# Norm squares summed on VectorE, an earlier first slab split, and a second norm without GpSimd

### What is the reference?

```python
mod = silu(c) @ ada_w + ada_b                       # six vectors of 1024
sh1, sc1, gt1, sh2, sc2, gt2 = split(mod, 6)
h = rms_norm(x, norm1_g) * (1 + sc1) + sh1
q, k, v, g_out, a_lr, u = split(h @ w_in, SPLITS)
o = gated_linear_attention(q, k, v, decay(a_lr))    # a state runs over all tokens
u = conv_branch(u)                                  # width 31, norm, swish, projection
x = x + gt1 * (concat(norm(o) * silu(g_out), u) @ w_out)
h = rms_norm(x, norm2_g) * (1 + sc2) + sh2          # the second norm
z_gate, z_val = split(conv3(h @ w_up), 2)
x = x + gt2 * ((silu(z_gate) * z_val) @ w_down)
return rms_norm(x, final_g)
```

### Which lines change?

In the opening ScalarE and VectorE split the slab of tile 0 after four of the eight key chunks instead of after all eight. VectorE adds the squares of chunks 1 to 4 onto chunk 0, so that `ones` is multiplied with four chunks instead of eight. One chunk of `prefix_ka(1)` follows every second row slab, and the other four chunks stand between the later steps. ScalarE writes the second copy of the bias and splits the slab ("ug", 0) ahead of its last chunk of `h`. The later vectors are loaded behind the last of the row slabs, alpha and wa behind ("ug", 0). In the second norm VectorE multiplies all eight chunks by the reciprocal root, ScalarE applies scale and shift twice (once into `h_hi`, once in place), VectorE takes the remainders, and GpSimd starts its next slab only when seven remainders are done. The two semaphore lists, left out here, change in names only.

```diff
@@ constants @@
 BY_VECTOR = 6
-X2_POOL = (1, 3, 5, 6, 7)
 TAPS_POOL = 4
@@ SyncE: the stream @@
                     load(resid.rearrange("p k t -> p (k t)"), a["xw"], "xw_in")
-                if name == ("x", 0):
+                if name == ("row", 2 * KD - 1):
                     load(vec[:, VEC["later"]:], a["vec"][:, VEC["later"]:], "vec_in")
+                if name == ("ug", 0):
                     load(alpha[:, :], a["alpha"], "alpha_in")
@@ GpSimd: before the slabs of the up-projection @@
                 if s == SLAB["val", 0] + 2:
-
-                    pool.wait_ge(sem["rstd2"], 1)
-                    for k in X2_POOL:
-                        nc.gpsimd.tensor_tensor(hx[:, k, EDGE:OUTW], resid[:, k, HALO:W], rstd_b[:, EDGE:OUTW], ALU.mult)\
-                            .then_inc(sem["x2_pool"], 1)
+                    pool.wait_ge(sem["h2_lo"], KD - 1)
                 if HI[s] == "pool":
@@ TensorE: the opening @@
             prefix_ka(0)
-            for k in range(KD):
-                pe.wait_ge(sem["sqw_done"], k + 1)
-                last = mm(bank(("ownsq", 0))[:, 0:W], ones[:, :], hx[:, k, :], start=(k == 0), stop=(k == KD - 1))
+            for k, done, count in ((5, "sqw_done", 6), (6, "sqw_done", 7), (0, "sqw_sum", 4), (7, "sqw_done", KD)):
+                pe.wait_ge(sem[done], count)
+                last = mm(bank(("ownsq", 0))[:, 0:W], ones[:, :], hx[:, k, :], start=(k == 5), stop=(k == 7))
             last.then_inc(sem["msw_done"], 1)
...
             for k in range(KD):
-                prefix_ka(1, k, k + 1)
                 row_part(KD + k, ps[5], k == 0, k == KD - 1)
+                if k % 2:
+                    prefix_ka(1, k // 2, k // 2 + 1)
             early_turned(1)
+            prefix_ka(1, 4, 5)
             pe.wait_ge(sem["mod_sum"], 2)
...
             last.then_inc(sem["bias_done"], 1)
+            prefix_ka(1, 5, 7)
             pe.wait_ge(sem["bias_ready"], 1)
             mm(ps[5][:, 0:NKA], ones[:, :], bias, start=True, stop=True).then_inc(sem["bias_done"], 1)
+            prefix_ka(1, 7, KD)
 
@@ ScalarE: key chunks @@
             for k in range(KD):
+                if k == 4:
+                    splits(1)
                 A(wk_hi[:, k, :], wk[:, k, :], ACT.Copy, scale=scale1[:, k:k + 1]).then_inc(sem["wk_hi_done"], 1)
@@ ScalarE: h of the window @@
             for k in range(0, KD, 2):
+                if k == 6:
+                    act.wait_ge(sem["bias_done"], 2)
+                    A(bias[:, :], ps[5][:, 0:NKA], ACT.Copy).then_inc(sem["bias_ready"], 1)
+                    splits(SLAB["ug", 0] + 1)
                 if k == 2:
...
                 A(hx[:, k, HALO:W], hx[:, k, HALO:W], ACT.Identity, scale=scale1[:, k:k + 1], bias=mod[:, k:k + 1])                    .then_inc(sem["h_mod"], 1)
-            act.wait_ge(sem["bias_done"], 2)
-            A(bias[:, :], ps[5][:, 0:NKA], ACT.Copy).then_inc(sem["bias_ready"], 1)
-            splits(SLAB["ug", 0] + 1)
 
@@ ScalarE: the second norm @@
             for k in range(KD):
-                act.wait_ge(sem["h2"], k + 1)
-                A(h_hi[:, k, EDGE:OUTW], hx[:, k, EDGE:OUTW], ACT.Copy).then_inc(sem["h2_hi"], 1)
+                act.wait_ge(sem["x2"], k + 1)
+                A(h_hi[:, k, EDGE:OUTW], hx[:, k, EDGE:OUTW], ACT.Identity, scale=scale2[:, k:k + 1], bias=mod[:, 24 + k:25 + k])
+                A(hx[:, k, EDGE:OUTW], hx[:, k, EDGE:OUTW], ACT.Identity, scale=scale2[:, k:k + 1], bias=mod[:, 24 + k:25 + k])\
+                    .then_inc(sem["h2"], 1)
 
@@ VectorE: the opening @@
             for k in range(KD):
+                if k == 4:
+                    splits(1)
                 dve.wait_ge(sem["wk_hi_done"], k + 1)
...
             splits(2)
+            for k in range(1, 5):
+                dve.wait_ge(sem["sqw_done"], k + 1)
+                if k > 1:
+                    dve.wait_ge(sem["sqw_sum"], k - 1)
+                V.tensor_tensor(hx[:, 0, :], hx[:, 0, :], hx[:, k, :], ALU.add).then_inc(sem["sqw_sum"], 1)
             dve.wait_ge(sem["rstdw"], 1)
...
             ins.then_inc(sem["hx_done"], 1)
+            row_sum(1, ps[5][:, 256:264])
             dve.wait_ge(sem["vec_in"], 32)
-            row_sum(1, ps[5][:, 256:264])
             dve.wait_ge(sem["mod_sum"], 2)
@@ VectorE: helpers of the second norm @@
 
-            def modulated(k):
-                if k in X2_POOL:
-                    dve.wait_ge(sem["x2_pool"], X2_POOL.index(k) + 1)
-                else:
-                    dve.wait_ge(sem["x2"], k // 2 + 1)
-                V.tensor_scalar(hx[:, k, EDGE:OUTW], hx[:, k, EDGE:OUTW], scale2[:, k:k + 1], mod[:, 24 + k:25 + k], ALU.mult, ALU.add)\
-                    .then_inc(sem["h2"], 1)
-
             def modulated_lo(k):
-                dve.wait_ge(sem["h2_hi"], k + 1)
+                dve.wait_ge(sem["h2"], k + 1)
                 V.tensor_tensor(h_lo[:, k, EDGE:OUTW], hx[:, k, EDGE:OUTW], h_hi[:, k, EDGE:OUTW].bitcast(F32), ALU.subtract)\
@@ VectorE: the second norm @@
                 .then_inc(sem["edge"], 1)
-            modulated(0)
+            normed(1)
             dve.wait_ge(sem["edge"], 1)
             V.tensor_tensor(ends, ends, scale_in[:, :].unsqueeze(2).broadcast_to(each), ALU.mult).then_inc(sem["edge"], 1)
-            modulated(1)
+            normed(2)
             dve.wait_ge(sem["edge"], 2)
...
             V.tensor_copy(h_hi[:, :, 0:EDGE], ends).then_inc(sem["edge"], 1)
+            normed(3)
             dve.wait_ge(sem["edge"], 4)
             V.tensor_tensor(h_lo[:, :, 0:EDGE], ends, h_hi[:, :, 0:EDGE].bitcast(F32), ALU.subtract).then_inc(sem["edge"], 1)
-            modulated_lo(1)
-            normed(2)
-            modulated(2)
-            modulated(3)
-            modulated_lo(2)
-            normed(4)
             for k in range(4, KD):
-                modulated(k)
-                modulated_lo(k - 1)
-            modulated_lo(KD - 1)
+                modulated_lo(k - 3)
+                normed(k)
+            for k in range(KD - 3, KD):
+                modulated_lo(k)
 
```

More of the change, by code:

```diff
@@ L204 @@
     "row_done row_out row_turned mod_sum scale1_ready halo_scale wk_hi_done wk_lo_done bias_done bias_ready "
-    "sqw_done msw_done lnw_done rstdw hx_done h_mod h_mod_odd h_hi h_lo "
+    "sqw_done sqw_sum msw_done lnw_done rstdw hx_done h_mod h_mod_odd h_hi h_lo "
     "hi_pool hi_act lo_dve lo_pool "
@@ L212 @@
     "mid_added turned_out cent_done cent_sq cent_out var_done gn_ln gn_rstd gn_done gn_silu pin_hi pin_lo pw_out p_hi p_lo "
-    "y_added sq2 sq2_sum ms2_done ln2 rstd2 x2 h2 x2_pool edge h2_hi h2_lo scale2_ready "
+    "y_added sq2 sq2_sum ms2_done ln2 rstd2 x2 h2 edge h2_lo scale2_ready "
     "conv_in conv_mid conv_done silu_done s_prod s_hi s_lo down_done d_added sq3 sq3_sum ms3_done ln3 rstd3 out_ready x3 out_scalar stored"
```

### What does the profiler show before the change?

One profiled execution on the slowest core, in us unless ns is written; L12 is line 12 of the kernel. 1 busy time (PEld: TensorE's weight loads), 2 busy tenths in 40 slices (PEclk: granted clock), 3 DMA queues, 4 the chain that ended last, 5 costly groups with the idle time before them and its releaser, 6 DMA issues.

```text
span 520.3 us, 9832 instructions; the slowest of 8 cores (517.7 to 520.3 us)
## 1 busy us (share of the span) xinstructions
PE 471.1 (91%) x3890; PEld 431.5 (83%) x3890; DVE 382.1 (73%) x636; ACT 256.7 (49%) x484; POOL 162.1 (31%) x122
## 2 busy tenths in 40 slices
PE   2478799999999999999979939999999999999993
PEld 0163799988998989888869938899999999999992
DVE  0224857699899998982675687876788888888855
ACT  2252686757767664634683334433434343434334
POOL 0001203011001222114252553444363636363502
PEclk9999899999999999979998969999999999999999
DMA  8999835577576766572257514478765655664002
GB/s 216 339 331 316 289 100 175 172 206 242 192 214 210 235 203 203 163 242 82 84 176 258 174 39 161 125 279 285 245 191 174 193 174 191 176 191 129 1 1 81
DMA packets 28061, 97.06 MB, mean 187 GB/s; under 512 B 3312, under 2 KB 4848, under 8 KB 27760
## 3 DMA queue, kind: packets, MB, share of 16 engines
q1 hardware_dynamic: 28016, 96.43, 58.4%
HBM read 95.37 MB, written 1.05 MB: 185 GB/s over the span
## 4 chain that ended last, share of the span: by engine, by line
PE 79%; DVE 8%; ACT 7%; DMA 4%; issue 2%; DVEq 0%; SPq 0%; ACTq 0%
PE ps L530 23%; PE ps L532 21%; PE ps L531 21%; PE ps L559 4%; DMA arena<-in_wk 3%; DVE low L1269 3%; PE ps L635 2%; ACT w_hi L972 2%; PE ps L573 1%; DMA raw<-in_rows 1%; PE ps L664 1%; DVE h_lo L1544 1%; PE ps L747 1%; PE ps L850 1%; ACT wk_hi L1020 1%
## 5 line engine op out<-in xcount | busy, mean ns | idle before, releaser
L530 PE MATMUL ps<-h_hi,w_hi 128*128 128x258 f32 (+1 forms) x576 | 170.0, 295 | 11.5 <-DVE h_lo L1624 8.3
L1269 DVE TENSOR_TENSOR low<-raw,w_hi 128x1024 fp32r<-128x1024 f32 (+1 forms) x99 | 159.9, 1649 | 9.4 <-ACT w_hi L972 9.1
L532 PE MATMUL ps<-h_hi,low 128*128 128x258 f32 (+1 forms) x576 | 166.2, 289 | 0.0
L531 PE MATMUL ps<-h_lo,w_hi 128*128 128x258 f32 (+1 forms) x576 | 165.8, 288 | 0.0
L530 PEld LDWEIGHTS ps<-h_hi,w_hi 128*128 128x128 f32 x576 | 111.4, 193 | 18.2 <-issue 13.6
L532 PEld LDWEIGHTS ps<-h_hi,low 128*128 128x128 f32 x576 | 111.7, 194 | 0.0
L531 PEld LDWEIGHTS ps<-h_lo,w_hi 128*128 128x128 f32 x576 | 111.5, 194 | 0.1
L438 POOL TENSOR_TENSOR low<-raw,w_hi 128x1024 fp32r<-128x1024 f32 x27 | 70.5, 2612 | 121.1 <-ACT w_hi L972 121.1
L972 ACT ACTIVATE w_hi<-raw 128x1024 fp32r<-128x1024 f32 (+1 forms) x104 | 103.4, 1030 | 0.2
L530 PE MATMUL ps<-km_hi,w_hi 128*128 128x256 f32 x288 | 83.3, 289 | 1.8 <-DVE low L1269 1.2
L532 PE MATMUL ps<-km_hi,low 128*128 128x256 f32 x288 | 81.4, 283 | 0.0
(11 more groups left out here) (208 smaller groups left out, 617.0 us busy)
## 6 DMA issues: line engine op xcount, KB each, us to landing
raw<-in_rows SPq DMA_DIRECT2D x48, 512.0 KB, 8.8
raw<-in_wup SPq DMA_DIRECT2D x44, 512.0 KB, 4.6
raw<-in_win SPq DMA_DIRECT2D x24, 512.0 KB, 7.1
raw<-in_wdown SPq DMA_DIRECT2D x22, 512.0 KB, 4.5
raw<-in_xt SPq DMA_DIRECT2D x14, 512.0 KB, 9.8
raw<-in_xp SPq DMA_DIRECT2D x14, 512.0 KB, 5.1
raw<-in_wout SPq DMA_DIRECT2D x8, 512.0 KB, 5.4
resid<-in_xw SPq DMA_DIRECT2D x1, 1152.0 KB, 19.0
```

Source lines behind the costliest of these rows:

```text
L530: mm(dst, wh, xh, start=start, stop=False)
L531: mm(dst, wh, xl, start=False, stop=False)
L532: return mm(dst, wl, xh, start=False, stop=stop)
L1269: V.tensor_tensor(low_of(SLABS[s])[:, 0:n], raw_of(SLABS[s])[:, 0:n], w_hi[SLOT[s]][:, 0:n].bitcast(F32), ALU.subtract).then_inc(sem["lo_d ...
```

### How fast was the old version?

| what | value |
|---|---|
| time, two runs | 521.55 and 540.0 us, median 530.77 us |
| the profiled execution: its time, its span | 522.09 us, 520.3 us |
| spans of the eight cores | 517.7 to 520.3 us |
| TensorE matmul busy | 471.1 us, 91% |
| VectorE busy | 382.1 us, 73% |
| ScalarE busy | 256.7 us, 49% |
| GpSimd busy | 162.1 us, 31% |
| the chain that ended last, by engine | PE 79%, DVE 8%, ACT 7%, DMA 4%, issue 2% |

### What was predicted before the run?

The prediction took TensorE, 91% busy, to bound the kernel, with idle or serial stretches where the change acts. From 522.1 us it took 8.2, 4 from the opening and 4.2 from the second norm: 513.9 us, range 511 to 518.

### What happened to the run time?

Faster: a run takes 0.61% less time than it did.

| | before | after |
|---|---|---|
| time, median | 522.22 us | 519.45 us |
| the profiled execution: its time, its span | 522.09, 520.3 us | 517.85, 516.0 us |
| spans of the eight cores | 517.7 to 520.3 us | 512.9 to 516.0 us |

The ratio is 0.9939, 95% interval 0.9926 to 0.9951: 3.2 us of 522.22. Executions in which one die ran at a lower clock, such as those of 540 us of the kernel before, count in the medians and not in the ratios, which is why the medians here lie 2.8 us apart.

The account below looks back on a forecast made before the run.

Parts of the forecast that it names:

- 4 us from the opening: Opening: earlier split, half the squares and fewer key chunks among the row slabs were to save 4 us.
- 4.2 from the second norm: Second norm: without GpSimd a 2.9 us chain from 300.92, TensorE starting near 304.0, 4.2 us sooner.
- The four chunks fit into later gaps of TensorE: Opening: four key chunks, some 0.5 us each, leave the eight rows and fit into later TensorE gaps.
- the landing of the last one: Opening: 12.4 MB come before the last row's end, 37.5 us at 331 GB/s, an estimated 42 with slow start.
- The early split: Opening: splitting after four key chunks moves about 1.7 us of work behind; TensorE starts near 27.0 instead of 28.70.
- the squares: Opening: the squares take 4.04 us in 16 matmuls; half of them go, 2.0 us.
- the 0.86 of the forecast: Second norm: later chunks come every 0.86 us, a multiply and a remainder, about what a chunk's six matmuls need.
- The contention: Second norm: the 16-column cast takes 2.31 us, read as slowed by GpSimd's simultaneous 2.60 us slab.
- The way named in the forecast for the gain to fail: GpSimd held back and VectorE's eight multiplies delay next slabs, rows meet the DMA: half given back; added waits make 523 us.

### Why was the prediction wrong?

The forecast was 513.9 us, 4 us from the opening and 4.2 from the second norm; 519.45 was measured, a ratio of 0.9939 (0.9926 to 0.9951), 3.2 us in all. **The main cause: the gain is the second norm's, and the opening, for which 4 us were forecast, gave nothing that could be measured, since four of its key chunks stood in the way of a serial chain.** With the new second norm alone and the old opening the kernel was at 0.9940 (0.9918 to 0.9963), the same as with both, give or take 1.3 us. The latest core began the third key tile at 64.56 us before the change and at 64.56 after it. With the four chunks moved out of the chain and behind it the kernel was at 0.9874 (0.9859 to 0.9889), 516.46 us: the opening was then worth 3.5 us over the new norm alone, give or take 1.4, close to the forecast's 4.

1. **"The four chunks fit into later gaps of TensorE" is the step that failed.** Of the eight key chunks that had stood among the row slabs, the change put four between the steps that follow: turning the rows, the shift product, and the two bias products. Those steps are a serial chain between TensorE, ScalarE and VectorE. With the clock at its lower level a chunk takes 0.7 us; on the slowest core the second bias product started 1.0 us after its input was ready, and on three cores the way from ScalarE's copy of the row sums to the first window projection took 9.6 to 9.7 us, where it had been 7.0. With the same four chunks moved behind the second bias product it took at most 8.4 us. So the place of four chunks cost 0.65%, 3.4 us, give or take 1 us by the two intervals.

   Where these 3.4 us lie the traces show in part. On one of the three cores 1.2 us are in the chain and 1.5 in the projection behind it, which then ran at the full clock. A run with all eight chunks back ahead of the row slabs also had a free chain, at most 8.2 us, but not the faster projection, and was at 0.9919 (0.9893 to 0.9945). So the chain is not the whole of it; what TensorE does right ahead of the projection counts too, as far as one trace of each shows. Another 0.9 us, on the mean of the cores, lie between the third key tile and the second norm. There the clock falls for a while between 210 and 240 us in all these kernels, and the way took 233.0 us where it did not fall, 234.3 to 235.1 where 0.94 was granted, 235.3 to 236.8 where 0.89 was. With the chunks behind the chain no core had 0.89; after the change three of eight had. Whether the place of the chunks brings that about, or it was luck of the traced execution, is open.

2. **The clock was left out of the sum.** Between 40 and 50 us it had been 1.00 on seven of eight cores before the change (0.94 on the eighth). After it, six of eight had 0.50 to 0.83. TensorE had come earlier to row slabs that had not landed and waited for them four times on the slowest core, 2.5 us in all; the clock fell there in the course of these waits. From then on the shift product took 2.04 us instead of 1.12, and matmuls of a chunk 0.43 instead of 0.29. Two cores kept the full clock: they took 7.0 us from the copy to the projection and began the third key tile at 61.1 and 61.5 us, where no core had been there before 63.6. They show what the opening could be worth. Since the slowest core sets the time, the cores at the low clock decided. What brings the clock down is only in part known. The two cores that kept it had waited for row slabs longer than the slowest core, 3.2 and 3.5 us in all against 2.5. And with a chunk ahead of each of the eight row slabs, as before the change, five of eight cores still had 0.77 to 0.92.

   The Trainium skill (TensorE: Matmul & The Clock Gate, "What's actually happening") says that the array's clock has two levels, 1.2 and 2.4 GHz, and that the default is the lower one, which activity releases. The trace agrees as to the two levels: from 40 to 50 us two cores were granted 1.00 and one 0.50.

3. **The rows were met by the DMA, and later than estimated.** The forecast saw that they would be, and put the landing of the last one at 42 us. On the slowest core its matmuls began at 43.27, so the copy of the rows came 2.2 us earlier on the mean of the cores (46.3 to 44.0), not the 4 us that the opening was to bring. The early split (first slab 1.5 us sooner on the mean of the cores, forecast 1.7) and the squares (4.04 to 2.10 us, forecast half) did as forecast.

4. **The second norm was right in mechanism, a little too large in size.** The start of the gate projection after VectorE's first multiply went from 7.26 us to 2.76, 4.5 us where 4.2 were forecast. But the first pair of projections then took 8.67 us instead of 7.82. TensorE stayed 0.4 us longer at half clock; and the last remainder took 2.23 us instead of 0.43, since GpSimd, released one remainder too early, started its 2.4 us slab beside it, for which TensorE waited 0.39 us. The chunks of `h` came every 0.98 us, the pace of ScalarE's two passes of 0.49, not the 0.86 of the forecast, but TensorE shows no wait for any of them except the last. What is left is 3.65 us in the traces; the norm alone measured 3.1 us, with an interval of 1.9 to 4.3. It was carried whole to the end: from there to the last projection's read it is 186.96 us in both kernels.

5. **The contention was right.** With GpSimd released at the reciprocal root the first edge step of VectorE took 2.32 us instead of 0.17 and TensorE waited 6.5 us instead of 3.8. Held back it is worth 1.4 us of time (0.9939 against 0.9965). That the rest of the norm's gain comes from five multiplies that left GpSimd and eight scale-and-shift steps that left VectorE is argued from what else changed; no run takes them apart. The Trainium skill (SBUF — State Buffer, "SBUF: two separate sides") says that the port pair which VectorE and GpSimd share is an exclusive lock: of a VectorE operation with two SBUF inputs and a GpSimd operation that reads SBUF, the one that starts first has it for the whole instruction. The trace agrees: GpSimd's subtraction ran from 302.57 to 305.15, and VectorE's, begun at 302.87, ended at 305.19.

The way named in the forecast for the gain to fail had two halves. That the next slabs come late after the norm did not occur, by the 186.96 us of item 4; that the rows meet the DMA did.

### What carries over to other kernels?

Work taken off a busy stage has to go somewhere. Before it is put into a "gap", look whether the gap is one side of a serial chain between engines, and put it behind the last link: here four chunks behind the chain instead of inside it were 0.9874 instead of 0.9939, and TensorE then did the projection that follows at the full clock. Cost a move by the slowest core and at both levels of the clock: here the stage that was made to wait for its DMA ran at 0.50 to 0.83 of the clock on six of eight cores and passed none of its 2.2 us on to the slowest. When GpSimd is held back for VectorE's sake, release it after the last short step and not before it.

### What did the runs show of the hardware that was not expected?

- TensorE's clock fell to half without a long idle stretch: on the slowest core of the changed kernel the waits from 30 to 50 us were 0.55, 1.13, 0.38 and 0.40 us, it was busy 8.3 and 9.0 of 10 us in the two windows, and it was granted 0.59 in the second. Identical programs on the eight cores of one execution kept 1.00 or fell to 0.50.
- The same code took up to 3.8 us longer on some cores than on others through the clock in one short stretch: from the third key tile to the second norm 233.0 us with 1.00 granted from 210 to 240 us, and up to 236.8 with 0.89, though TensorE was busy for 29.3 and 29.4 of these 30 us.
- A VectorE step of 16 columns, 0.17 us alone, takes 2.3 us when it starts inside GpSimd's subtraction of 1024 columns. Each of three versions of the norm had one such collision: on the cast of 16 columns before the change (2.31 us), on the last remainder of 256 columns after it (2.23 us, 0.43 alone), and on the first edge step with GpSimd not held back (2.32 us).
